# A bidirectional gated recurrence: one score product per level for both directions, and a head walked as one unit

## The chip, the cores and the metric

The kernel runs on one core of one Trainium2 chip. The metric is the device time of one execution in microseconds; lower is better. The whole inference step is one program; the change touches one stage of it, the recurrent mixer of layer 1.

## What is computed

A two-layer backbone over 1280 tokens (256 of context, 1024 latent). Layer 1's mixer projects the normed tokens to q, v, two forget gates (forward, backward) and an output gate; each of 8 heads of 128 channels runs a gated linear recurrence in both directions. In the reference (cut):

```python
def gla_chunk_scan(q, k, v, log_f, s0):
    lower = jnp.tril(jnp.ones((REC_CHUNK, REC_CHUNK), dtype=bool))
    def step(S, inp):
        qc, kc, vc, gc = inp
        b = jnp.cumsum(gc, axis=2)
        inter = jnp.einsum('bhtd,bhde->bhte', qc * jnp.exp(b), S)
        rel = jnp.where(lower[None, None, :, :, None],
                        b[:, :, :, None, :] - b[:, :, None, :, :], -jnp.inf)
        scores = jnp.einsum('bhtd,bhsd,bhtsd->bhts', qc, kc, jnp.exp(rel))
        intra = jnp.einsum('bhts,bhse->bhte', scores, vc)
        ...
o_fw, s_fw = gla_chunk_scan(q, k_fw, v, lf_fw, s0_fw)
o_bw, s_bw = gla_chunk_scan(flip(q), flip(k_bw), flip(v), flip(lf_bw), s0_bw)
o = o_fw + flip(o_bw)
o = o * lax.rsqrt(jnp.mean(o * o, axis=-1, keepdims=True) + EPS)
o = o * r_onorm_g * silu(zg);  out = o @ r_w_out
```

## The kernel before

Tokens are ten tiles of 128. A head's channels lie on the 128 partitions and the 1280 tokens along the free axis, so an operation over a whole head is 128x1280 and one over every other half-block is 128x640.

The scores of a 128-token tile are a 128x128 matrix, built by levels. At level 64, 32, 16 and 8 each block of 2h tokens has a query half and a key half; both are scaled by exponentials of prefix sums relative to the border between them, one product per tile gives all pairs, and a mask picks those that belong to the level. The 8x8 blocks on the diagonal are a last product with keys and queries of their own (`DK`, `DQ`). The backward direction has its own prefix sums and swaps the halves. So a direction has five score products (`L64`, `L32`, `L16`, `L8`, `DK`), each of ten matmuls into three PSUM banks `rec_pg` (four, four and two tiles), and each moved by VectorE under a mask into `AT` (lines 2547, 2551/2552 and 2555). A sixth product, `INTER`, gives the ten keys-times-values matrices from which VectorE rolls the state along the tiles (`states`, line 2428); its keys are transposed first (`kt`, line 2268), through ScalarE copies to `kT`. An item goes through `pre` (VectorE subtracts reference sums, then ScalarE takes exponentials), `post` (VectorE multiplies by q or k), `prod` (TensorE), `fin` (VectorE eviction).

After both directions `prod_o` (lines 2276 to 2278) forms the output, 30 matmuls; `fin_o` evicts it, `norm` squares it on ScalarE and reduces on VectorE, `y` scales it, `prod_y` (line 2282) transposes it, and `fin_y` (line 2590) writes it out to DRAM.

TensorE also projects the next head meanwhile. A projection is 25 steps (`p`, 0 to 24) of eight matmuls, 128x256: five steps for q, five for each gate, ten for v and the output gate. The steps rotate over three PSUM banks `pz`: step i waits until ScalarE has copied step i-3. The copy of step i-1 is what ScalarE does at the place of step i in the order.

The order is one hand-written list, `rec_order`, of tokens; every engine walks the same list and does its part of each token. Nothing overtakes on an engine: where an engine waits inside a token, all its later tokens stand behind it. Before, the list is made of two units per head, one for each direction. The gates of the next unit (`sig`, `fk`, `logf`, `scan`, `etot`: sigmoid by exp, ln, exp; logarithm; prefix sums; exponentials of the totals) run inside the present unit. Exp and Ln each need a table load on ScalarE when they alternate. In the last head, which has no projection to feed, 28 half products of the output projection (`w`) fill places.

The scan, whose length matters here (the restart mask makes 64-token prefix sums; `X8` is the clamped one for the diagonal blocks; for d=1 both are turned into suffix sums):

```python
steps.link(dve, TS(r4, z, FLOOR, None, ALU.max))
steps.give(nc.vector.tensor_tensor_scan(X[:, :], restart[:, :], z, 0.0, ALU.mult, ALU.add))
steps.link(dve, nc.vector.tensor_tensor_scan(X8[:, :], restart[:, :], r4, 0.0, ALU.mult, ALU.add))
```

Of the kernel before, what the change touches and what calls it, by code (L numbers as in the profile page):

```python
# [2058 lines left out]
def rec_order():  # L2059

    def unit(h, d, ps, tail):
        nh, nd = (h, 1) if d == 0 else (h + 1, 0)
# [1 line left out]
        following = lambda *kinds: [(nh, (k, nd)) for k in kinds if nh < RH]
        proj = lambda i: [((h, ("p", n - NP_STEPS)) if n >= NP_STEPS else (h + 1, ("p", n))) for n in ps[i] if n >= NP_STEPS or h + 1 < RH]
        o = here(*([("z_last",)] if h == RH - 1 and d == 0 else [])) + here(("post", d, L64)) + proj(0) + here(("prod", d, L64), ("pre", d, L32), ("post", d, INTER), ("kt", d)) + proj(1)
        o += here(("pre", d, L16), ("post", d, L32), ("fin", d, L64)) + proj(2)
        o += here(("prod", d, L32), ("pre", d, L8), ("post", d, L16)) + following("sig")  # L2070
        o += here(("fin", d, L32)) + proj(3) + here(("prod", d, INTER), ("pre", d, DK), ("post", d, L8), ("pre", d, DQ))
        o += here(("fin", d, INTER)) + following("fk") + proj(4) + here(("prod", d, L16), ("post", d, DK), ("post", d, DQ))
        o += following("logf") + here(("fin", d, L16)) + proj(5) + here(("prod", d, L8))
        o += here(("fin", d, L8)) + proj(6) + here(("prod", d, DK))
        if d == 0:
            return o + proj(8) + following("scan") + here(("fin", d, DK)) + following("etot") + proj(7) + [(nh, ("pre", nd, L64)), (nh, ("pre", nd, INTER))]
        last = h == RH - 1
        if last:
            halves = [(h, ("w", n, c, k)) for n, c in ((0, 0), (0, 1), (1, 0), (1, 1)) for k in range(RH - 1)]
            for before, part in ((L64, halves[0:20]), (L16, halves[20:24])):  # L2080
                x = o.index((h, ("prod", 1, before)))
                o[x:x] = part
# [717 lines left out]
```

## Time and profile before

| | us |
|---|---|
| time, median of 3 runs (4145.16 to 4153.25) | 4147.64 |
| span of the profiled execution | 4147.0 |
| recurrence stage, first projection to the last `prod_y` | 1996.8 to 3080.4 |
| one head in the middle, `prod_y` to `prod_y` | 128.4 |
| stage 1990 to 3086: PE / VectorE / ScalarE busy | 1034.7 / 857.2 / 530.3 |

The profile gives the execution's span alone and no device time of its own; the span is taken for its time and lies 0.6 us under the median. A timeline row gives the start of a group of like instructions, its length, the engine, line, operation and operands, how many there were, and in brackets the idle time before it with what ended it. One float32 matmul is two instructions on PE, so ten matmuls read x20; a transpose is one. The end of an instruction is later than the start of the next where they overlap, so work is counted here from start to start.

### The profile page before, as it was taken

The numbers are of one execution on the slowest core, as the hardware profiler recorded it, in microseconds if no ns is written. First come the engines' busy times: TensorE is split into PE (matmuls) and PEld (weight loads), VectorE is DVE, ScalarE is ACT, GpSimd is POOL, SyncE is SP. The second block draws the span as 40 slices with busy tenths as digits, with TensorE's granted clock in tenths as the row PEclk, the third lists the DMA queues.
The fourth block names the chain that finished last, engine by engine and source line by source line (L and its number), as shares of the span: only waits on it lengthen the run. The fifth ranks groups of instructions, "written<-read, shape, count | busy, mean of one in ns | idle before, by whom it ended". The sixth has DMA issues, their size and how long they took to land. (4 is left out here: it accounts for less than half of the span.)

```text
span 4147.0 us, 56349 instructions
## 1 busy us (share of the span) xinstructions
PE 3888.1 (94%) x24035; PEld 3136.3 (76%) x24035; DVE 1740.8 (42%) x2860; ACT 1139.7 (27%) x2164; POOL 201.2 (5%) x237
## 2 busy tenths in 40 slices
PE   7999989999799999999899999999879699999998
PEld 3444456654599999997788888888854599999997
DVE  3325457745411111111468788888875411111112
ACT  4010135533211011110444555445534211011112
POOL 1010000000000000000000000000000000000000
PEclk9999989999899999999899999999989899999999
DMA  5432010023888888887210100100223688888886
GB/s 191 142 124 76 16 51 1 1 88 112 279 266 260 258 257 258 252 257 246 67 29 29 30 29 17 35 29 25 81 86 116 208 267 260 258 255 259 254 254 237
DMA packets 507896, 617.88 MB, mean 149 GB/s; under 512 B 17282, under 2 KB 467508, under 8 KB 501632
## 3 DMA queue, kind: packets, MB, share of 16 engines
q1 hardware_dynamic: 482400, 518.89, 38.6%
q0 software_dynamic: 21984, 84.77, 7.3%
q10 hardware_dynamic: 3264, 10.63, 0.6%
q8 instruction: 191, 3.13, 0.3%
q14 instruction: 57, 0.47, 0.0%
HBM read 561.08 MB, written 53.15 MB: 148 GB/s over the span
## 5 line engine op out<-in xcount | busy, mean ns | idle before, releaser
L1866 PEld LDWEIGHTS moe_pgu<-step_hnT,expert_w 128*128 128x128 f32 x8192 | 1115.3, 190 | 20.3 <-issue 20.3
L1866 PE MATMUL moe_pgu<-step_hnT,expert_w 128*128 128x160 f32 x8192 | 1123.4, 300 | 7.1 <-DVE moe_hT L2013 4.0
L2013 DVE TENSOR_TENSOR moe_hT<-moe_sg,moe_pgu 128x160 f32<-128x160 f32 x256 | 81.9, 321 | 970.4 <-PE moe_pgu L1866 960.3
L1878 PE MATMUL moe_pol<-expert_w,moe_hT 128*128 128x256 f32 x2048 | 457.5, 381 | 2.4 <-DVE moe_hT L2013 1.0
L1934 ACT ACTIVATE moe_sg<-moe_pgu 128x160 f32<-128x160 f32 x256 | 77.5, 303 | 1307.4 <-PE moe_pgu L1866 1295.6
L2217 PE MATMUL l_psm<-step_hnT,rec_w 128*128 128x256 f32 x1920 | 425.7, 380 | 3.5 <-ACT l_zc L2300 1.9
L1878 PEld LDWEIGHTS moe_pol<-expert_w,moe_hT 128*128 128x128 f32 x2048 | 383.2, 190 | 59.0 <-DVE moe_hT L2013 9.9
L2217 PEld LDWEIGHTS l_psm<-step_hnT,rec_w 128*128 128x128 f32 x1920 | 362.1, 191 | 51.6 <-ACT l_zc L2300 2.3
L2221 PE MATMUL l_psm<-rec_w,step_hnT 128*128 128x256 f32 x1280 | 282.4, 379 | 0.0
L2221 PEld LDWEIGHTS l_psm<-rec_w,step_hnT 128*128 128x128 f32 x1280 | 240.4, 190 | 31.3
L2025 DVE SCALAR_TENSOR_TENSOR moe_ol<-moe_pol,step_gates,moe_gate_f 128x512 f32<-128x512 f32 x64 | 48.0, 750 | 434.6 <-PE moe_pol L1878 434.6
L2258 PE MATMUL rec_pg<-rec_ring 128*128 128x128 f32 x1600 | 195.7, 280 | 27.6 <-DVE rec_tot L2434 22.0
L2258 PEld LDWEIGHTS rec_pg<-rec_ring 128*128 128x128 f32 x1600 | 189.8, 195 | 40.5 <-issue 32.5
L533 PE MATMUL hin_psm<-step_hnT,hin_w 128*128 128x512 f32 (+1 forms) x576 | 215.4, 530 | 2.7 <-DVE step_hnT L637 2.7
L533 PEld LDWEIGHTS hin_psm<-step_hnT,hin_w 128*128 128x128 f32 x576 | 108.9, 193 | 110.0 <-issue 87.4
L1916 ACT ACTIVATE step_hnT<-moe_pxt,step_modcol 128x128 f32<-128x128 f32 x288 | 108.2, 456 | 177.1 <-PE moe_pxt L1839 177.1
L2555 DVE COPY_PREDICATED rec_AT<-rec_maskb,rec_pg 128x512 f32<-128x512 uint8 (+1 forms) x192 | 109.9, 626 | 47.0 <-PE rec_pg L2258 45.5
L1797 POOL DMA_INDIRECT scratch_xm<-moe_ol,step_idx x31 | 49.1, 1585 | 1444.5 <-DVE moe_ol L2025 1444.5
L1888 PE MATMUL moe_poc<-expert_w,moe_hT 128*32 128x256 f32 x2048 | 117.2, 381 | 0.0
L1122 PE MATMUL att_to_ps<-step_ident,l0a_p 128*128 128x128 f32 x672 | 100.1, 287 | 12.1 <-issue 11.0
L1183 DVE TENSOR_REDUCE att_nmax<-att_s_ps 128x1 f32<-128x1280 f32 (+1 forms) x80 | 99.1, 1273 | 27.3 <-PE att_s_ps L1104 26.8
L1122 PEld LDWEIGHTS att_to_ps<-step_ident,l0a_p 128*128 128x128 f32 x672 | 73.0, 144 | 42.0 <-issue 29.6
(445 smaller groups left out, 4436.4 us busy)
## 6 DMA issues: line engine op xcount, KB each, us to landing
expert_w<-in_moe_w_gu SPq DMA_DIRECT2D x256, 1024.0 KB, 10.5
expert_w<-in_moe_w_down SPq DMA_DIRECT2D x128, 1024.0 KB, 13.4
late_w<-in_mod_w POOLq DMA_DIRECT2D x24, 1024.0 KB, 5.2
rec_w<-in_r_w_in SPq DMA_DIRECT2D x40, 512.0 KB, 4.0
scratch_xm<-op_x ACTq DMA_DIRECT2D x20, 512.0 KB, 2.6
scratch_xn<-op_xn POOLq DMA_DIRECT2D x20, 512.0 KB, 5.4
mod_w<-in_mod_w SPq DMA_DIRECT2D x8, 1024.0 KB, 16.5
op_mod<-in_mod_w SPq DMA_DIRECT2D x8, 1024.0 KB, 8.4
```

The costliest lines, as they stand in the source:

```text
L533: m = nc.tensor.matmul(psm[j % NPS][:, 0:n * P], w[:, i % 2, k, parts(i)[part], :], hnT[:, k, t0 * P:(t0 + n) * P], start=(k == 0), stop=( ...
L1122: m = nc.tensor.transpose(bank("t", i, g)[:, n * P:(n + 1) * P], p[:, i % 2, r, a * P:(a + 1) * P], S["ident"][:, :])
L1183: nc.vector.tensor_reduce(nmax[:, x:x + 1], s_ps[:, r, 0:nk * P], AX_X, ALU.max, negate=True).then_inc(maxed, 1)
L1866: m = nc.tensor.matmul(pgu[2 * (f % 2) + part][:, :], w[j][:, k, (f % 2) * P:(f % 2 + 1) * P], ring[:, k, e % 8, :], start=(k == 0), stop= ...
L1878: m = nc.tensor.matmul(pol[q // 2][:, (q % 2) * SW:(q % 2 + 1) * SW], hT[:, k, 0:CL], w[8 + q][:, k, :], start=(k == 0), stop=(k == KD - 1))
L1888: m = nc.tensor.matmul(poc[32 * q:32 * q + CP, :], hT[:, k, CL:CC], w[8 + q][:, k, :], start=(k == 0), stop=(k == KD - 1), tile_position=( ...
L1916: r = nc.scalar.activation(dst, src, ACT.Identity, bias=mc[:, layer, 3, c, k:k + 1], scale=mc[:, layer, 4, c, k:k + 1])
L2013: nc.vector.tensor_tensor(hT[:, f, :], sg[:, f % 2, :], pgu[2 * (f % 2) + 1][:, :], ALU.mult).then_inc(multiplied, 1)
L2217: m = nc.tensor.matmul(pz[i % 3][:, 0:2 * P], w[:, k, n // NZU, :], hnT[:, k, c0:c0 + 2 * P], start=(k == 0), stop=(k == KD - 1))
L2221: m = nc.tensor.matmul(pz[i % 3][:, 0:2 * RD], hnT[:, k, t * P:(t + 1) * P], w[:, k, 3:5, :].rearrange("p a c -> p (a c)"), start=(k == 0) ...
L2258: into_banks(h, (d, i), lambda o, t: nc.tensor.matmul(o, kb[:, t * P:(t + 1) * P], qb[:, t * P:(t + 1) * P], start=True, stop=True))
L2555: last = nc.vector.copy_predicated(at, maskb[:, j:j + 1, :].broadcast_to([P, nt, P]), src)
```

## The change

`rec_order` is rewritten: a head is one unit. The items become `D0`, `D1` (diagonal blocks forward, backward), `B0`, `B1` (the level 64 of either direction), `I0`, `I1` (state keys) and one `L32`, `L16`, `L8` each for both directions. In a block, the query half of one direction is the key half of the other, so both directions' keys fit in one buffer and both directions' queries in another; one product gives the pairs above and below the diagonal and one mask takes both. `B0` and `B1` share buffers and are multiplied once, as `prod B1`. There are six score products and evictions per head instead of ten. `AT` is zeroed by GpSimd each head, so that the first eviction can be a masked copy. Prefix sums, totals and keys get a copy per direction; the backward `scan 1` runs behind `prod I0` of its own head. The three sigmoids of the next head (two gates and q) are batched by function on ScalarE. The ring of buffers has seven places instead of five. SyncE's `next_loads` waits for the last scan as well.

```diff
-USES = [(d, i) for d in range(2) for i in (L64, L32, INTER, L16, L8, DK)] + ["o", "yT"]
+D0, B0, I0, B1, I1, L32, L16, L8, D1 = range(9)
+KEYS = {D0: 0, B0: 2, B1: 2, I0: 4, I1: 4, L32: 5, L16: 0, L8: 2, D1: 5}
+QUERIES = {D0: 1, B0: 3, B1: 3, L32: 6, L16: 1, L8: 3, D1: 6}
+USES = [D0, I0, B1, I1, L32, L16, L8, D1, "o", "yT"]
...
+        o += here(("prod", D0), ("pre", I0), ("post", B0), ("fin", D0)) + proj(2) + here(("g_clamp",), ("post", I0), ("kt", 0)) + proj(1)
+        o += here(("prod", I0), ("s_e", "g"), ("scan", 1), ("etot", 1), ("pre", B1), ("s_l", "g"), ("s_x", "g"), ("fin", I0), ("pre", I1)) + proj(5)
+        o += here(("post", B1), ("gate",), ("prod", B1), ("pre", L32), ("post", I1), ("fin", B1)) + proj(2) + here(("kt", 1)) + proj(1)
+        o += here(("prod", I1), ("post", L32), ("pre", L16), ("fin", I1)) + proj(2) + begun(6)
+        o += here(("prod", L32), ("post", L16), ("pre", L8), ("fin", L32)) + proj(2) + begun(8)
+        o += here(("prod", L16), ("post", L8), ("pre", D1), ("fin", L16)) + following(("clamp", 0), ("clamp", "q")) + proj(2) + begun(8)
+        o += following(("clamp", 1), ("s_e", 0), ("s_e", "q"), ("s_e", 1))
+        o += here(("prod", L8), ("post", D1)) + following(("s_l", 0), ("s_l", "q"), ("s_l", 1)) + here(("fin", L8)) + following(("s_x", 0)) + proj(3) + begun(6)
+        o += following(("s_x", "q"), ("s_x", 1), ("fk", 0)) + here(("prod", D1)) + following(("q_sig",), ("logf", 0)) + here(("fin", D1)) + following(("fk", 1)) + proj(1)
+        o += here(("prod_o",)) + following(("scan", 0), ("etot", 0), ("pre", D0), ("pre", B0), ("logf", 1)) + here(("fin_o",))
+        o += proj(2) + here(("norm",)) + following(("post", D0)) + here(("y",)) + proj(1) + here(("prod_y",), ("fin_y",)) + proj(1)
...
             sp.wait_ge(yT_ready, 3 * (RH - 1))
+            sp.wait_ge(x_ready, 2 * RH)
             next_loads(sp)
...
+                if h:
+                    full(pool, h - 1, "o")
+                nc.gpsimd.memset(AT[:, :, :], 0.0).then_inc(at_zero, 1)
...
+                    if item in (D0, D1):
+                        rq = ring[:, QUERIES[item], :]
+                        nc.scalar.activation(rk, rq, ACT.Exp, scale=-1.0)
+                        nc.scalar.activation(rq, rq, ACT.Exp).then_inc(exped, 1)
...
+                        for d in range(2):
+                            xb = blocks(X[:, d, :], hh)
+                            ref = wide(reference(X[:, d, :], d, hh), hh)
+                            TT(blocks(rk, hh)[:, :, d, :], xb[:, :, d, :], ref, ALU.subtract)
+                            last = TT(blocks(rq, hh)[:, :, qhalf(d), :], xb[:, :, qhalf(d), :], ref, ALU.subtract)
...
-                            last = nc.vector.copy_predicated(at, maskb[:, j:j + 1, :].broadcast_to([P, nt, P]), src)
+                            last = nc.vector.copy_predicated(at, mask, src)
```

What stands in a row now on ScalarE, first place: the copies of projection steps around the backward scan of a head. `l_qvg<-l_psm 128x256` is such a copy (line 2322); the first one here is that of step 1, the three of the last row those of steps 2 to 4. `rec_etot` is `etot 1`, lines 2384/2385 the exponentials of `B1`, 2352 and 2357 the Ln and Exp of the output gate's sigmoid, 2387/2388 those of `I1`.

```order
L2322 ACTIVATE l_qvg<-l_psm 128x256
L2347 ACTIVATE rec_ring<-rec_ring 128x1280
L2365 ACTIVATE rec_etot<-rec_tot 128x20
L2384 ACTIVATE rec_ring<-rec_X 128x10x64
L2385 ACTIVATE rec_ring<-rec_ring 128x10x64
L2352 ACT_TABLE_LOAD
L2352 ACTIVATE rec_ring<-rec_ring 128x1280
L2357 ACT_TABLE_LOAD
L2357 ACTIVATE rec_ring<-rec_ring 128x1280
L2387 ACTIVATE rec_ring<-rec_X 128x10x64
L2388 ACTIVATE rec_ring<-rec_ring 128x10x64
L2322 ACTIVATE l_qvg<-l_psm 128x256 x3
```

Before, the same engine at the backward scan of a head: `rec_etot` waits for the scan, and copies (line 2300) stand close on both sides.

```order
L2348 ACT_TABLE_LOAD
L2348 ACTIVATE l_zc<-l_zc 128x1280
L2300 ACTIVATE l_zc<-l_psm 128x256 x4
L2351 ACT_TABLE_LOAD
L2351 ACTIVATE rec_etot<-rec_tot 128x20
L2300 ACTIVATE l_zc<-l_psm 128x256 x2
L2367 ACTIVATE rec_ring<-rec_X 128x10x64
```

What moved: ten instructions, among them the wait for the scan and a gate's sigmoid that was elsewhere, now stand between two copies in a row.

ScalarE, second place, at the end of a head: from the totals of the next head's forward scan to the square of the output (line 2400). Lines 2372/2373 are the exponentials of the next `D0`, 2384/2385 of its `B0`, 2361 is `logf 1`, 2324/2325 the copies of a v-and-gate step (here of steps 20 and 21, with the number of the PSUM tile), 2402/2403 the norm's Ln and Exp.

```order
L2365 ACTIVATE rec_etot<-rec_tot 128x20
L2372 ACTIVATE rec_ring<-rec_ring 128x1280
L2373 ACTIVATE rec_ring<-rec_ring 128x1280
L2384 ACTIVATE rec_ring<-rec_X 128x10x64
L2385 ACTIVATE rec_ring<-rec_ring 128x10x64
L2361 ACT_TABLE_LOAD
L2361 ACTIVATE rec_gates<-rec_gates 128x1280
L2324 ACTIVATE l1_qvg<-l1_psm0 128x128
L2325 ACTIVATE l1_qvg<-l1_psm0 128x128
L2324 ACTIVATE l1_qvg<-l1_psm1 128x128
L2325 ACTIVATE l1_qvg<-l1_psm1 128x128
L2400 ACTIVATE rec_ring<-rec_y 128x1280
```

Before, at the same place:

```order
L2351 ACTIVATE rec_etot<-rec_tot 128x20
L2328 ACTIVATE rec_ring<-rec_ring 128x1280
L2336 ACTIVATE rec_ring<-rec_ring 128x1280
L2382 ACTIVATE rec_ring<-rec_y 128x1280
L2384 ACT_TABLE_LOAD
```

What moved: the two sigmoid ends between the totals and the square are gone from here, and four exponentials, a table load, a Ln and two steps' copies have come in.

## Rows read from the trace of the kernel before

**Rows 1.** Windows: stretch, length, PE, PEld, DVE, ACT, POOL busy, PEclk, DMA share, GB/s.

```profile
2460.00:2590.00 130.00, 125.35 (x738) 113.13 (x739) 107.06 (x147) 66.59 (x100) 1.61 (x3) 1.00 0.09 28
```

**Rows 2.** Groups of the stage 1990 to 3086: score products and masked evictions.

```profile
L2258 PE MATMUL rec_pg<-rec_ring 128*128 128x128 f32 x1600 | 195.7, 280 | 27.6 <-DVE rec_tot L2434 22.0 <-DVE rec_AT L2555 4.2 <-DVE rec_ring L2534 1.0
...
L2555 DVE COPY_PREDICATED rec_AT<-rec_maskb,rec_pg 128x512 f32<-128x512 uint8 (+1 forms) x192 | 109.9, 626 | 47.0 <-PE rec_pg L2258 45.5
```

**Rows 3.** Timeline of PE in one head of the middle, `prod_y` to `prod_y`.

```profile
2460.76 1.31 PE L2282 MATMUL rec_pg<-step_ident,rec_y 128*128 128x128 f32 x10 [1.37 <-DVE rec_y L2584]
2461.90 10.53 PE L2221 MATMUL l_psm<-rec_w,step_hnT 128*128 128x256 f32 x48
...
2475.72 2.39 PE L2258 MATMUL rec_pg<-rec_ring 128*128 128x128 f32 x20
2477.95 0.60 PE L2268 MATMUL l_psm<-step_ident,rec_ring 128*128 128x128 f32 x4
...
2479.51 7.07 PE L2217 MATMUL l_psm<-step_hnT,rec_w 128*128 128x256 f32 x32
...
2574.01 0.38 PE L2276 MATMUL rec_pg<-rec_zv,rec_AT 128*128 128x128 f32 x2
...
2580.71 7.07 PE L2221 MATMUL l_psm<-rec_w,step_hnT 128*128 128x256 f32 x32
2589.15 1.31 PE L2282 MATMUL rec_pg<-step_ident,rec_y 128*128 128x128 f32 x10 [1.37 <-DVE rec_y L2584]
```

**Rows 4.** Timeline of DVE in the same head: operations that begin and follow the chains.

```profile
2464.67 0.82 DVE L2533 TENSOR_TENSOR rec_ring<-rec_ring,l_zc 128x640 f32<-128x640 f32 x1
...
2494.60 0.17 DVE L2414 MEMSET rec_St<- 128x128 f32 x1 [2.08 <-PE rec_pg L2253]
...
2498.73 1.49 DVE L2461 TENSOR_TENSOR rec_ring<-rec_ring,l_zc 128x1280 f32<-128x1280 f32 x1
...
2508.85 0.83 DVE L2469 TENSOR_SCALAR rec_ring<-l_zc 128x1280 f32<-128x1280 f32 x1
...
2521.82 0.18 DVE L2478 COPY rec_tot<-rec_X 128x20 f32<-128x20 f32 x1
...
2564.66 0.68 DVE L2551 TENSOR_TENSOR rec_dtmp<-rec_pg,rec_maskf 128x512 f32<-128x512 f32 x1
...
2568.61 0.89 DVE L2467 TENSOR_SCALAR rec_kk<-rec_ring,rec_oml 128x1280 f32<-128x1280 f32 x1
```

**Rows 5.** Timeline of ACT in the same head: a copy, a table load, an activation.

```profile
2465.56 0.28 ACT L2302 ACTIVATE rec_zv<-l_psm 128x128 f32<-128x128 f32 x1 [3.56 <-PE l_psm L2221]
...
2490.20 1.28 ACT L2344 ACT_TABLE_LOAD   x1
2491.49 1.27 ACT L2344 ACTIVATE l_zc<-rec_ring 128x1280 f32<-128x1280 f32 x1
```

**Rows 6.** Timeline of PE: the first work after idle stretches, and its usual length.

```profile
319.17 6.49 PE L755 MATMUL cv_psu<-l0h_uT,cv_fwd 128*96 128x512 f32 x8 [5.06 <-PEq L80]
325.49 3.60 PE L755 MATMUL cv_psh<-l_filt,cv_fwd 128*96 128x512 f32 x8
...
484.06 0.63 PE L953 MATMUL qkv_ptq<-step_ident,qkv_z 128*128 128x128 f32 x4 [3.27 <-ACT l0a_kT L987]
...
3003.68 4.41 PE L2258 MATMUL rec_pg<-rec_ring 128*128 128x128 f32 x20 [5.72 <-DVE rec_tot L2434]
```

**Rows 7.** Timeline of PE and SPq: start, first and last head.

```profile
1996.84 45.13 PE L2217 MATMUL l_psm<-step_hnT,rec_w 128*128 128x256 f32 x208 [1.60 <-PEq L80]
...
2203.97 1.31 PE L2282 MATMUL rec_pg<-step_ident,rec_y 128*128 128x128 f32 x10 [1.37 <-DVE rec_y L2584]
...
2986.02 1.29 SPq L1224 DMA_DIRECT2D l_zc<-in_r_w_out  x3
...
3014.03 2.74 PE L2247 MATMUL l_psm<-l_zc,step_hnT 128*128 128x512 f32 x6
...
3080.40 2.40 PE L2282 MATMUL rec_pg<-step_ident,rec_y 128*128 128x128 f32 x10 [7.26 <-DVE rec_y L2584]
```

More of the change, by code:

```diff
@@ L2059, in rec_order, with head @@
 def rec_order():
-    def unit(h, d, ps, tail):
-        nh, nd = (h, 1) if d == 0 else (h + 1, 0)
+    def head(h):
+        last = h == RH - 1
         here = lambda *toks: [(h, t) for t in toks]
[L2066 to L2082, printed above, removed]
-        o += ([] if last else [(nh, ("q",))]) + here(("g",)) + ([] if last else [(nh, ("q_ln",))]) + here(("g_ln",), ("fin", d, DK))
-        o += [(h + 1, ("p", n)) for n in tail[0] if not last] + (halves[24:] if last else []) + here(("prod_o",))
-        o += following("scan", "etot") + ([] if last else [(nh, ("q_sig",))]) + here(("g_sig",), ("fin_o",)) + here(("gate",), ("norm",))
-        o += [(h + 1, ("p", n)) for n in tail[1] if not last]
-        o += ([] if last else [(nh, ("pre", nd, L64)), (nh, ("pre", nd, INTER))])
-        return o + here(("y",), ("prod_y",), ("fin_y",)) + [(h + 1, ("p", n)) for n in tail[2] if not last]
@@ L2090, in rec_order @@
-    first = lambda *ns: [(0, ("p", n)) for n in ns]
-    o = first(*range(11)) + [(0, ("q",)), (0, ("q_ln",)), (0, ("sig", 0)), (0, ("fk", 0))] + first(11) + [(0, ("logf", 0))]
-    o += first(12, 13) + [(0, ("scan", 0)), (0, ("q_sig",)), (0, ("etot", 0))] + first(*range(14, 18))
-    o += [(0, ("pre", 0, L64)), (0, ("pre", 0, INTER))]
+        following = lambda *toks: [] if last else [(h + 1, t) for t in toks]
+        steps = iter(range(NP_STEPS))
+        proj = lambda n: [] if last else [(h + 1, ("p", next(steps))) for _ in range(n)]
@@ new lines, in head @@
+        assert last or next(steps, None) is None
+        assert not last or next(halves, None) is None
+        return o
+    start = lambda *ns: [(0, ("p", n)) for n in ns]
+    at = lambda *toks: [(0, t) for t in toks]
+    o = start(*range(11)) + at(("clamp", 0), ("clamp", "q"), ("s_e", 0), ("s_e", "q")) + start(11) + at(("s_l", 0), ("s_l", "q"), ("s_x", 0), ("s_x", "q"))
+    o += start(12) + at(("fk", 0), ("q_sig",), ("logf", 0)) + start(13) + at(("scan", 0), ("etot", 0)) + start(14, 15) + at(("pre", D0), ("pre", B0))
@@ L2094, in rec_order @@
+    o += start(16) + at(("clamp", 1), ("s_e", 1), ("s_l", 1), ("s_x", 1)) + start(17) + at(("post", D0), ("fk", 1), ("logf", 1)) + start(*range(18, NP_STEPS))
     for h in range(RH):
-        ps0 = [[0], [1], [2], [3], [4], [5], [], [9, 10], [6, 7, 8]]
-        if h == 0:
-            ps0[0:2] = [[NP_STEPS + n for n in range(18, 21)], [NP_STEPS + n for n in range(21, NP_STEPS)] + [0, 1]]
-        o += unit(h, 0, ps0, None) + unit(h, 1, [[11], [12], [13], [14], [15], [16], []], [[17, 18, 19], [20, 21], [22, 23, 24]])
+        o += head(h)
@@ L2478, in step @@
[L2478 removed]
+                    d = tok[1]
+                    z, c8, x = gates[:, d, :], ring[:, CLAMP_BUF[d], :], X[:, d, :]
+                    dve.wait_ge(log_f, 2 * h + d + 1)
+                    steps.link(dve, TS(c8, z, FLOOR, None, ALU.max))
+                    steps.give(nc.vector.tensor_tensor_scan(x, restart[:, :], z, 0.0, ALU.mult, ALU.add))
+                    steps.link(dve, nc.vector.tensor_tensor_scan(X8[:, :], restart[:, :], c8, 0.0, ALU.mult, ALU.add))
```

443 lines of the change are left out of this document (228 added, 215 removed).

## The prediction

> **What bounds the kernel now.** I read the windows first, then the groups of the stage, then the timelines of all engines over one head. In the 130 us of the window, PE is busy for 125.4, VectorE for 107.1, ScalarE for 66.6 [rows 1]: PE sets the pace, VectorE is close behind. One head takes 128.39 us, from 2460.76 to 2589.15, and the waits in between are of about 1 us [rows 3]. From start to start, a product of ten matmuls costs 2.23 us (2475.72 to 2477.95), a transposition 1.56 (to 2479.51), a projection step 3.46 ((10.53 - 0.17) / 3), `prod_o` 6.70 (2574.01 to 2580.71), `prod_y` 1.14 [rows 3]. So a head has 25 x 3.46 + 12 x 2.23 + 2 x 1.56 + 6.70 + 1.14 = 124.2 us of PE work, and 4.2 of waits.
>
> **What is removed.** Four score products per head: 4 x 2.23 = 8.9 us of PE, which leaves 115.3. Four masked evictions on VectorE: three instructions of 626 ns each [rows 2], 1.7 net of overlap, 6.9 per head. The subtractions of the three shared levels become twelve half-width ones (0.74 each from start to start) for six full ones (1.4), +0.5. ScalarE's exponentials keep their sum: two full ones for four halves. ScalarE saves four of twelve table loads (1.28 each [rows 5]). VectorE lands near 100 us a head, ScalarE near 61. By sums PE would still be the bound, with 71 us less over eight heads. But sums don't see the order: the list decides which engine waits, so I walk one middle head along it, t = 0 at the start of `prod_y`.
>
> **Chain A, from `prod_y` to projection step 5.** VectorE ends `fin_y` at 3.9 (2460.76 to 2464.67) [rows 3, 4]. `pre I0` and `post B0`, three half-width operations [rows 4], 6.2. PE starts `prod D0` at 1.14 + 3.46 = 4.6; its eviction ends at 7.9. `g_clamp` 8.6, `post I0` (four halves) 11.7. Then the backward scan, which was inside the forward unit before: 2508.85 to the end of the totals at 2522.00 is 13.15 us [rows 4], so 24.8. `etot 1` over ScalarE and back 25.3, `pre B1` 26.1. ScalarE: two half exponentials 27.5; table load and Ln 1.28 + 1.27 + gaps [rows 5] 30.1; table load and Exp 32.6; the two halves of `I1` (VectorE had `states`, 4.13 from 2494.60 to 2498.73 [rows 4], and `pre I1` ready at 30.8) 33.9; only now the copy of step 2, 34.2. PE has 1.14 + 3.46 + 2.23 + 2 x 3.46 + 1.56 + 3.46 + 2.23 + 2 x 3.46 = 27.9 us of work until it wants step 5, which needs that copy's bank. It **waits 6.3 us**. Nothing covers this: `prod B1` stands behind step 5 in PE's list.
>
> **PE's own run.** From step 5 to the end of step 15: 11 x 3.46 + 4 x 2.23 + 1.56 = 48.5, t = 82.7. The three sigmoids of the next head stand behind the copy of step 15 on ScalarE: copy, three Exp, load and three Ln, load and the first of three Exp end at 94.6; VectorE's `fk 0` and `q_sig` follow, 99.4. PE starts `prod D1` at 82.7 + 4 x 3.46 + 2.23 = 98.8, and its first bank is out at 99.9, half a microsecond later: near a tie. `fin D1` 3.95 (2564.66 to 2568.61) [rows 4] plus its masked copies, 104.0.
>
> **Chain B, from `fin D1` to the next `prod_y`.** `fk 1` 3.3 us, 107.3. `scan 0` 6.6, half of the backward one, 113.9. `etot 0` 114.4, `pre D0` 115.9. ScalarE: two whole exponentials 118.3, `B0`'s halves 119.6, load and Ln of `logf 1` 122.1, the copies of steps 20 and 21 (two of 0.28 each [rows 5], overlapping) 123.0, and only then the square, 124.3, though VectorE has handed over the output at 118.4. VectorE: reduction, scaling, gate product 127.5; `post D0`, two whole ones, 130.3; `y` 131.9. PE has finished step 22 at 118.0, waits for the copy of step 20 until 122.6, ends step 23 at 126.1 and **waits 5.8 us** for `y`.
>
> **The period is 132.0 us, against 128.39: +3.6.** PE loses 16.7 us to waits where it lost 4.2, which is more than the 8.9 that it was spared. Where the 1 us waits of before went doesn't matter; these two are late next.
>
> **What a wait of this length does to PE.** After 5.06 us idle, eight matmuls took 6.49 us where the same take 3.60; after 5.72 idle a product took 4.41, where a usual one shows 2.39 [rows 6, 3]. After 3.27 us idle, four transposes took 0.63, as usual [rows 6]. That is close to twice as long, so the work ran at the lower of the clock's two levels, 1.2 GHz for 2.4. So the 6.3 us before step 5 should cost a further 1.9 to 2.9 us on the path; I take 2.0, the nearer row. The second pair of waits (4.6 and 5.8) costs nothing if the slow stretch falls into step 23, and up to 1.9 if it falls into `prod_y` and `D0`; I take 0.5. Period 134.5. The Trainium skill, page "TensorE: Matmul & The Clock Gate", section on oscillation, says that idle gaps which come back in every iteration put the array back to half rate each time; that speaks against this change, and by it both places would pay, 136.5 or so a head. The trace agrees for gaps above 5 us and shows no cost at 3.27.
>
> GpSimd's clearing of `AT` has no row. It starts behind the issue of the head's output DMA, and `fin D0` wants it near 6.2. The nearest whole-head operation is ScalarE's, 1.27 us [rows 5], which just fits; at twice that it costs 1.2. I take 0.
>
> **Head 0.** All 25 steps now run before `prod D0`: 86.4 us from 1996.84 [rows 7], and steps 16, 19 and 20 wait 1.9, 2.1 and 0.4 for copies that stand behind head 0's own scan, exponentials and sigmoid. `prod D0` at 2087.7, and 127.3 later `prod_y` at 2215.0, against 2203.97 [rows 7]: +11.0; with the slow restart before step 5, +13.
>
> **Last head.** No projections, so it runs at VectorE's pace. SyncE now asks for the output projection's weights only after the last scan, t = 24.8; before, the first `w` ran 28.0 us after the request (2986.02 to 3014.03) [rows 7]. It can run at about 50 to 53, and `prod L32` stands behind six of them, about 1 us late; the last six delay `prod D1` by 5. Walked through, the head takes 97.0 from `prod_y` to `prod_y`, against 3080.40 - (2203.97 + 6 x 128.39) = 106.1: -9.1. PE is sparse there and partly at half rate, in both kernels; I take -8, between -10 and -5.
>
> **Sum.** 13 + 6 x (134.5 - 128.39) - 8 = +41.7. The profiled span of 4147.0 is 0.6 under the median, so the times are comparable: 4147 + 42 = **4189 us**.
>
> **Rivals.** (1) *The waits stay, the clock stays full.* 11.0 + 6 x 3.6 - 9.1 = +23.6: 4171. For it: PE is densely busy before each wait, unlike at 3003.68. Against: 319.17. (2) *PE stays the bound, the kernel gets faster.* If nobody waits, 8 x 8.9 = 71 us go: 4076. The mechanism is a chain A of under 27.9 us and a chain B that ends before PE's 118 + 3.5. What speaks for it is that each engine's sum is far below the period; against it the 13.15 us of scan and four table loads or Exp/Ln in series, each from a row. The sign turns where A and B together are 3.6 us shorter than walked (6.1 with the slow clock): an error of 5% in 68 us. The Trainium skill, "Trace Analysis" (section on identifying the most-contended engine), says to optimise the engine of highest occupancy first; by it this change takes 71 us off. The window agrees that PE is that engine, but it has no slot for an order. (3) *The chains are some 3 us shorter*: within 8 us of now. (4) *Both restarts and the clearing cost their upper bound*: 132.0 + 2.9 + 1.9 + 1.2 = 138.0, +57.7 for six, 14 for head 0, -7: about 4212.
>
> **Chances.** Forecast 0.50, (1) 0.23, (2) 0.06, (3) 0.09, (4) 0.12. A measurement of this kernel tells 0.2%, 8.3 us, from no change. Faster by more takes (2) and a quarter of (3), 0.08; the same 0.07; slower 0.85. The range goes from 4150 (rival 1 with the chains 3 us a head shorter) to 4214; some 0.11 lies under it, some 0.07 above. The stages ahead of and behind the recurrence are untouched.
>
> **What would show it.** In the profile after: PE's steps 3 and 4 together, then an idle of 6 us ended by ScalarE's copy; `scan 1` followed by a solid chain on ScalarE; a wait of 4 to 6 us before `prod_y` put down to VectorE's `y`; the square starting later than the end of `fin_o` by 4 us; heads 132 to 137 us apart; masked evictions 144 instead of 192, whatever the time. Wrong would be: a head below 128, waits before step 5 below 3 us, or VectorE busy in more than 90% of a head, which would make it the bound instead of the order.

## The result

| | before | after |
|---|---|---|
| time, median of 4 runs each, us | 4146.9 | 4204.3 |
| ratio, 95% interval | | 1.0136 (1.0122 to 1.0151) |
| span of the profiled execution | 4147.0 | 4203.1 |
| recurrence stage, first projection to last `prod_y` | 1083.6 | 1141.2 |
| one head in the middle | 128.4 | 136.5 |

The kernel is 1.36% slower, 57 us, and the recurrence stage alone accounts for it: it is 57.6 us longer. TensorE has less to do than before and takes longer. First the groups of the whole execution: the score products are x960 instead of x1600 [rows 2]. The masked evictions are 144, x120 and x24 on `rec_dtmp`, where the kernel before had 240: the x192 of [rows 2] and two groups of x24 that multiply by the mask (lines 2547 and 2551). The change does what it says.

```profile
L2276 PE MATMUL rec_pg<-rec_ring 128*128 128x128 f32 x960 | 117.1, 278 | 13.1 <-DVE rec_ring L2556 13.1
...
L2587 DVE COPY_PREDICATED rec_AT<-rec_maskb,rec_pg 128x512 f32<-128x512 uint8 (+1 forms) x120 | 70.3, 631 | 105.7 <-PE rec_pg L2276 105.0
L2584 DVE COPY_PREDICATED rec_dtmp<-rec_maskb,rec_pg 128x512 f32<-128x512 uint8 (+1 forms) x24 | 15.3, 638 | 9.6 <-PE rec_pg L2276 7.9
```

The window of one head, `prod_y` to `prod_y`, with the columns of [rows 1]:

```profile
2491.51:2628.05 136.54, 121.61 (x651) 107.82 (x651) 99.31 (x133) 59.03 (x86) 2.79 (x4) 0.95 0.09 27
```

The shares of the three busy engines have fallen: VectorE 99.3 of 136.5, ScalarE 59.0, PE 121.6. PE's own work at the full clock would be 115.3; some of the 121.6 is slow matmuls, as PEclk 0.95 says where [rows 1] has 1.00. No engine bounds this head; the order does. PE's timeline over it, to set beside [rows 3], gives the two places:

```profile
2491.51 1.58 PE L2300 MATMUL rec_pg<-step_ident,rec_y 128*128 128x128 f32 x10 [3.82 <-DVE rec_y L2612]
2492.89 5.07 PE L2239 MATMUL l_psm<-rec_w,step_hnT 128*128 128x256 f32 x16
2497.80 2.39 PE L2276 MATMUL rec_pg<-rec_ring 128*128 128x128 f32 x20
...
2508.50 3.62 PE L2235 MATMUL l_psm<-step_hnT,rec_w 128*128 128x256 f32 x16
...
2514.19 7.07 PE L2235 MATMUL l_psm<-step_hnT,rec_w 128*128 128x256 f32 x32
2527.36 13.57 PE L2235 MATMUL l_psm<-step_hnT,rec_w 128*128 128x256 f32 x48 [6.10 <-ACT l_qvg L2322]
2540.76 2.39 PE L2276 MATMUL rec_pg<-rec_ring 128*128 128x128 f32 x20
...
2618.96 5.26 PE L2239 MATMUL l_psm<-rec_w,step_hnT 128*128 128x256 f32 x16 [4.50 <-ACT l_qvg L2325]
2628.05 1.58 PE L2300 MATMUL rec_pg<-step_ident,rec_y 128*128 128x128 f32 x10 [3.82 <-DVE rec_y L2612]
```

Steps 3 and 4 (2514.19) are followed by 6.10 us of nothing. Steps 5 to 7 then take 13.57, where x48 took 10.53 [rows 3]. At the head's end step 23 waits 4.50 and takes 5.26 for a usual 3.62, `prod_y` waits 3.82, and step 24 (2492.89) takes 5.07. The clock in the first wait and behind it, against a stretch in the middle of the head:

```profile
2521.30:2526.50 5.20, 0.00 (x0) 0.00 (x0) 4.68 (x10) 5.16 (x6) 0.00 (x0) 1.00 0.39 113
2527.00:2533.00 6.00, 5.64 (x13) 4.54 (x14) 5.93 (x9) 0.76 (x3) 0.00 (x0) 0.50 0.00 0
...
2561.00:2568.00 7.00, 7.00 (x43) 6.43 (x43) 6.90 (x11) 0.81 (x2) 0.00 (x0) 1.00 0.01 2
```

PEclk, the granted clock, is 1.00 for most of the wait, 0.50 behind it, the 1.2 GHz level, and 1.00 in the middle, with 13 matmul instructions in 6 us and 43 in 7.

Why step 5 waits stands on ScalarE's timeline. From the totals of the backward scan (`rec_etot`) on, it waits once, for 1.09 us, and then works from 2519.17 to 2527.76 without a gap; the three copies are last in the row:

```profile
2517.85 0.22 ACT L2365 ACTIVATE rec_etot<-rec_tot 128x20 f32<-128x20 f32 x1 [7.33 <-DVE rec_tot L2491]
2519.17 0.74 ACT L2384 ACTIVATE rec_ring<-rec_X 128x640 f32<-128x640 f32 x1 [1.09 <-DVE rec_ring L2528]
...
2520.55 1.28 ACT L2352 ACT_TABLE_LOAD   x1
2521.84 1.27 ACT L2352 ACTIVATE rec_ring<-rec_ring 128x1280 f32<-128x1280 f32 x1
2523.13 1.28 ACT L2357 ACT_TABLE_LOAD   x1
2524.42 1.27 ACT L2357 ACTIVATE rec_ring<-rec_ring 128x1280 f32<-128x1280 f32 x1
2525.60 0.72 ACT L2387 ACTIVATE rec_ring<-rec_X 128x640 f32<-128x640 f32 x1
...
2526.85 0.91 ACT L2322 ACTIVATE l_qvg<-l_psm 128x256 f32<-128x256 f32 x3
```

The 7.33 us at its front is ScalarE waiting for VectorE's scan; the copy of step 2, whose result had long been in PSUM, stood behind that wait.

At the head's end VectorE waits for the square. Its timeline, then ScalarE's:

```profile
2614.43 0.15 DVE L2604 COPY rec_pace<-rec_pace 128x1 f32<-128x1 f32 x1
2620.58 1.49 DVE L2607 TENSOR_REDUCE rec_ms<-rec_ring 128x10 f32<-128x1280 f32 x1 [5.99 <-ACT rec_ring L2400]
```

```profile
2615.87 1.28 ACT L2361 ACT_TABLE_LOAD   x1
2617.17 1.27 ACT L2361 ACTIVATE rec_gates<-rec_gates 128x1280 f32<-128x1280 f32 x1
...
2619.28 1.26 ACT L2400 ACTIVATE rec_ring<-rec_y 128x1280 f32<-128x1280 f32 x1
```

The output was handed over at 2614.58 (2614.43 + 0.15); the square started 4.7 us later, behind the exponentials of `B0`, `logf 1` and four copies.

### The profile page after: what moved, and what is told of

Read it like the earlier page. It is cut to its first block and busy times, and to the rows that moved or that the text cites. A ratio compares the mean times of both kernels' runs of the same rounds, so it can differ in the third digit from the quotient of the medians.

```text
span 4203.1 us, 54821 instructions
## 1 busy us (share of the span) xinstructions
PE 3864.5 (92%) x23395; PEld 3101.0 (74%) x23395; DVE 1688.2 (40%) x2765; ACT 1094.9 (26%) x2086; POOL 210.8 (5%) x245
## 5 line engine op out<-in xcount | busy, mean ns | idle before, releaser
L2235 PE MATMUL l_psm<-step_hnT,rec_w 128*128 128x256 f32 x1920 | 445.2, 392 | 44.3 <-ACT l_qvg L2322 42.7
L2235 PEld LDWEIGHTS l_psm<-step_hnT,rec_w 128*128 128x128 f32 x1920 | 375.2, 198 | 99.8 <-issue 47.2
L2239 PE MATMUL l_psm<-rec_w,step_hnT 128*128 128x256 f32 x1280 | 308.1, 401 | 33.6 <-ACT l_qvg L2325 31.5
L2239 PEld LDWEIGHTS l_psm<-rec_w,step_hnT 128*128 128x128 f32 x1280 | 255.8, 204 | 76.1 <-ACT l_qvg L2325 36.8
L2276 PEld LDWEIGHTS rec_pg<-rec_ring 128*128 128x128 f32 x960 | 116.7, 195 | 17.5 <-DVE rec_ring L2556 13.4
L2276 PE MATMUL rec_pg<-rec_ring 128*128 128x128 f32 x960 | 117.1, 278 | 13.1 <-DVE rec_ring L2556 13.1
L2587 DVE COPY_PREDICATED rec_AT<-rec_maskb,rec_pg 128x512 f32<-128x512 uint8 (+1 forms) x120 | 70.3, 631 | 105.7 <-PE rec_pg L2276 105.0
```

What stands on the lines that cost most here:

```text
L2235: m = nc.tensor.matmul(pz[i % 3][:, 0:2 * P], w[:, k, n // NZU, :], hnT[:, k, c0:c0 + 2 * P], start=(k == 0), stop=(k == KD - 1))
L2239: m = nc.tensor.matmul(pz[i % 3][:, 0:2 * RD], hnT[:, k, t * P:(t + 1) * P], w[:, k, 3:5, :].rearrange("p a c -> p (a c)"), start=(k == 0) ...
L2276: into_banks(h, item, lambda o, t: nc.tensor.matmul(o, kb[:, t * P:(t + 1) * P], qb[:, t * P:(t + 1) * P], start=True, stop=True))
```

## The experiments

Theory: the two places above set the period (the row of small tasks on ScalarE and VectorE, not the work of an engine), and the slow clock behind each wait adds to it. The rivals were that PE's work still sets the period, that its idle time would swallow any change there, and that the slow clock costs nothing. All kernels differ from the changed one only as shown. "Period" is the mean distance of `prod_y` over six heads, "stage" runs from the first projection to the last `prod_y`.

| kernel | time, us | ratio to before | period | stage |
|---|---|---|---|---|
| before | 4146.9 | | 128.4 | 1083.6 |
| after | 4204.3 | 1.0136 | 136.5 | 1141.2 |
| steps 4, 22, 23 twice | 4187.1 | 1.0093 (1.0076 to 1.0110) | 133.6 | 1118.7 |
| the same and half a step | 4183.7 | 1.0081 (1.0064 to 1.0098) | 133.3 | 1115.7 |
| products twice | 4271.4 | 1.0297 (1.0280 to 1.0314) | 145.3 | 1208.5 |
| copies first | 4137.7 | 0.9980 (0.9969 to 0.9991) | 126.5 | 1071.3 |
| gate later | 4184.5 | 1.0098 (1.0081 to 1.0115) | 133.3 | 1121.9 |
| square first | 4159.7 | 1.0028 (1.0016 to 1.0041) | 129.9 | 1093.5 |
| both | 4099.4 | 0.9883 (0.9866 to 0.9899) | 121.2 | 1032.9 |
| norm first | 4089.0 | 0.9864 (0.9847 to 0.9880) | 120.0 | 1025.8 |
| output first | 4102.0 | 0.9892 (0.9875 to 0.9908) | 121.5 | 1036.2 |

The part of the span outside the stage varies from 3060 to 3069 us between these kernels though its code is the same, so where two times differ by a few us, period and stage say more than the time.

### Does PE's work count? The products twice

```diff
+                    times = 2 if item in (B1, L32, L16, L8) else 1
-                    into_banks(h, item, lambda o, t: nc.tensor.matmul(o, kb[:, t * P:(t + 1) * P], qb[:, t * P:(t + 1) * P],
-                                                                      start=True, stop=True))
+                    into_banks(h, item, lambda o, t: [nc.tensor.matmul(o, kb[:, t * P:(t + 1) * P], qb[:, t * P:(t + 1) * P],
+                                                                       start=True, stop=True) for _ in range(times)][-1])
```

> The products of the levels B1, L32, L16 and L8 are computed twice by TensorE (8.9 us more a head), which puts back the TensorE time that the change took out of these levels, and nothing else. Theory (TensorE's own run from step 5 to the product D1 lies on the path that repeats from head to head): the period of a head grows by nearly all of it, 7 to 8 times 8.9 us, 4266 to 4275 us. It follows that the removed product work was worth that much to the change, and the waits took back more. Rival (TensorE idles 15 to 20 us a head, and that swallows the added work): 4204, no change.

The period grew by 8.7 us for the 8.9 added (a mean of six heads that took 143.6 to 146.4), and the stage by 67.3. PE idles in each head and still pays for nearly every microsecond put between step 5 and `prod D1`: with both waits fixed by other engines, that run lies between them and is part of the path. So the removed products were worth their full 8.9 us a head; the change took back 17.

### More work in the waits

```diff
-                for k in range(KD):
+                for k in [k for _ in range(2 if h and n in (4, 22, 23) else 1) for k in range(KD)]:
```

> Steps 4, 22 and 23 of the next head's projection are computed twice in heads 1 to 7 (three times 16 more matmuls a head: 10.4 us of TensorE work that nothing needs), so that TensorE has no idle time over some 3 us before step 5, step 23 and prod_y. Theory (the order of the small tasks sets the period, and the slow clock behind the waits adds 4.5 us a head): the work goes into waits that are there anyway and the clock stays full, so the period of a head falls from 136.5 to about 132.0, and the kernel from 4204 to about 4172 us (7 times 4.5 less). Rival (the slow clock costs nothing, the chain through VectorE and ScalarE is late anyway): no change, 4204. Second rival (TensorE's work sets the period): 10.4 us more in each head, up to 4277.

With 10.4 us a head more to do, the kernel is 17 us faster. So PE's work at these places isn't the bound, and the slow clock does cost. But only 3.0 of the 4.5 us came back. PE's timeline shows why: steps 3, 4 and 4 again (2508.59) at full speed, and steps 5 to 7 behind a wait of 2.80 in three heads of this one kernel.

```profile
2256.31 10.60 PE L2235 MATMUL l_psm<-step_hnT,rec_w 128*128 128x256 f32 x48 [2.80 <-ACT l_qvg L2322]
...
2508.59 10.53 PE L2235 MATMUL l_psm<-step_hnT,rec_w 128*128 128x256 f32 x48
2521.92 12.17 PE L2235 MATMUL l_psm<-step_hnT,rec_w 128*128 128x256 f32 x48 [2.80 <-ACT l_qvg L2322]
...
2655.53 13.61 PE L2235 MATMUL l_psm<-step_hnT,rec_w 128*128 128x256 f32 x48 [2.80 <-ACT l_qvg L2322]
```

The same wait of 2.80 us cost nothing, 1.64 and 3.08 us (against 10.53), where I had counted on nothing; in the other heads the slow work was step 24. The first of these heads took 132.03 us, the walked 132.0; the other two 133.61 and 135.05. The mean of the six is 133.6. The second kernel adds half a step, eight matmul instructions, to shorten this wait (cut, against the changed kernel):

```diff
-                for k in range(KD):
+                more = h > 0 and n == 4
+                ks = (list(range(KD // 2)) if more else []) + list(range(KD)) * (2 if h and n in (4, 22, 23) else 1)
+                for j, k in enumerate(ks):
...
-                                             start=(k == 0), stop=(k == KD - 1))
+                                             start=(k == 0), stop=(k == KD - 1 or (more and j == KD // 2 - 1)))
```

> As the kernel with steps 4, 22 and 23 computed twice, and the first half of step 4 once more (8 further matmuls, 1.73 us a head), so that of the wait of 2.8 us before step 5, which still showed a slow restart (12.17 us for three steps that take 10.53), 1.1 us are left. Theory (the walked period of 132.0 us is right, and what remained of the excess was the slow restart): step 5 runs at the full clock, the period falls from 133.6 to 132.0, 4187 - 7 times 1.6 = about 4176 us. Rival (the added matmuls delay something): 4187 or more, up to 4199.

The medians differ by 3.4 us and the runs overlap (4176.9 to 4186.5 against 4181.8 to 4187.9), and the period only fell from 133.6 to 133.3, so the expectation for the whole was wrong. The timeline (its lines are numbered two higher) has both cases side by side: one of its six heads, from 2488.10 to 2620.14, and the start of the next.

```profile
2488.10 1.31 PE L2302 MATMUL rec_pg<-step_ident,rec_y 128*128 128x128 f32 x10 [1.91 <-DVE rec_y L2614]
...
2522.41 10.60 PE L2237 MATMUL l_psm<-step_hnT,rec_w 128*128 128x256 f32 x48 [1.07 <-ACT l_qvg L2324]
...
2620.14 1.45 PE L2302 MATMUL rec_pg<-step_ident,rec_y 128*128 128x128 f32 x10 [1.92 <-DVE rec_y L2614]
2621.39 5.20 PE L2241 MATMUL l_psm<-rec_w,step_hnT 128*128 128x256 f32 x16
```

Steps 5 to 7 are at full speed in all heads, and this head takes 132.04 us, again the 132.0 that was walked. In the other five (133.55 to 133.59) a slow stretch fell into `prod_y` and step 24 instead, as at 2621.39, 5.20 for 3.62, behind a wait of only 1.92. The order gives 132.0; the rest of the period is slow restarts, and what triggers them isn't the length of the last wait alone.

### The copies ahead of the backward sums

```diff
-        o += here(("prod", I0), ("s_e", "g"), ("scan", 1), ("etot", 1), ("pre", B1), ("s_l", "g"), ("s_x", "g"), ("fin", I0), ("pre", I1)) + proj(5)
+        o += here(("prod", I0), ("s_e", "g")) + proj(2) + here(("scan", 1), ("etot", 1), ("pre", B1), ("s_l", "g"), ("s_x", "g"), ("fin", I0), ("pre", I1)) + proj(3)
```

> Only the order is changed: the two projection steps 3 and 4 stand ahead of the scan and the sums of direction 1 instead of behind the task pre I1, so that ScalarE copies their results before it waits for the exponentials of these sums. Theory: the wait of 6.1 us before step 5 goes, and with it the 3.0 us of half clock behind it, 9.1 us in each of seven heads: about 4140 us, back at or below the kernel before. Rival (the sums that now come later make the state task I1 late, and VectorE, busy 79 %, takes the same time elsewhere): within 10 us of 4204.

As expected, and a little more: 10.0 us a head for 9.1, and with all of the change's other work in place the kernel is a little faster than before. PE runs steps 3 to 7 without an idle entry, and `prod B1` follows:

```profile
2482.28 17.43 PE L2235 MATMUL l_psm<-step_hnT,rec_w 128*128 128x256 f32 x80
2499.55 2.39 PE L2276 MATMUL rec_pg<-rec_ring 128*128 128x128 f32 x20
```

Each copy runs a place behind its step, so what moved on ScalarE are the copies of steps 2 and 3, 0.38 us each, to ahead of the wait for the sums. They cost the sums nothing: ScalarE had been idle there for 7.33 us.

### Only the gate's sigmoid behind the copies

```diff
-        o += here(("prod", I0), ("s_e", "g"), ("scan", 1), ("etot", 1), ("pre", B1), ("s_l", "g"), ("s_x", "g"), ("fin", I0), ("pre", I1)) + proj(5)
+        o += here(("prod", I0), ("s_e", "g"), ("scan", 1), ("etot", 1), ("pre", B1), ("fin", I0), ("pre", I1)) + proj(2) + here(("s_l", "g"), ("s_x", "g")) + proj(3)
```

> Of the changed kernel, only ScalarE's Ln and Exp of the output gate's sigmoid (two table loads of 1.28 and two operations of 1.27 us) move from ahead of the exponentials of I1 to behind the copies of steps 2 and 3; the wait for the backward sums stays ahead of these copies. Theory (the wait before step 5 is the length of ScalarE's whole chain ahead of the copy of step 2): the copy comes 5.1 us earlier, the wait shrinks from 6.1 to about 1.0 and its slow restart of 3.0 goes, 8.1 us in each of seven heads: about 4147 us, the kernel before. Rival (the backward sums alone make the copy late): the wait stays above 3 us, 4180 or more.

A miss: the wait shrank by 1.6 us, not by 5.1.

```profile
2512.58 0.74 ACT L2387 ACTIVATE rec_ring<-rec_X 128x640 f32<-128x640 f32 x1 [3.48 <-DVE rec_ring L2533]
...
2514.36 12.08 PE L2235 MATMUL l_psm<-step_hnT,rec_w 128*128 128x256 f32 x48 [4.54 <-ACT l_qvg L2322]
```

The first row is ScalarE, the second PE. Where the sigmoid stood, ScalarE now waits 3.48 us for `pre I1`, which on VectorE stands behind `fin I0`. Two chains ran side by side into the same copy, 5.1 us of sigmoid on ScalarE and 3.5 of states on VectorE, and taking one away uncovered the other. The number is the rival's, but not its reason: neither the sums alone nor the sigmoid alone makes the copy late.

### The square ahead of the next head's work

```diff
-        o += here(("prod_o",)) + following(("scan", 0), ("etot", 0), ("pre", D0), ("pre", B0), ("logf", 1)) + here(("fin_o",))
-        o += proj(2) + here(("norm",)) + following(("post", D0)) + here(("y",)) + proj(1) + here(("prod_y",), ("fin_y",)) + proj(1)
+        o += here(("prod_o",)) + following(("scan", 0), ("etot", 0), ("pre", D0)) + here(("fin_o",))
+        o += proj(2) + here(("norm",)) + following(("pre", B0)) + here(("y",)) + following(("post", D0)) + proj(1) + here(("prod_y",), ("fin_y",)) + proj(1) + following(("logf", 1))
```

> Only the order is changed: the head's Square is read from fin_o ahead of ScalarE's logf 1 and of pre B0, that is, logf 1 stands at the end of the head, pre B0 behind norm, and y ahead of post D0. Theory: the Square runs about 4.7 us earlier, VectorE's wait of 6.0 us for it shrinks to about 1.3, and prod_y and step 24 come earlier with it, the slow clock there among it: 5.9 to 7.3 us in each of seven heads, 4153 to 4163 us. Rival (the end of the head isn't on the path, since the wait before step 5 takes up what is won here): no change, 4204.

6.7 us a head, inside the forecast. Three tasks changed places (`logf 1`, `pre B0`, and `y` with `post D0`), and no run tells their shares apart. In the head from 2470.10 on PE is through with step 4 1.65 us earlier after `prod_y`, since step 24 runs at the full clock, and the chain to step 5 ends 0.43 later; so the wait there grows by 2.08 to 8.18. The slow restart behind it is smaller, not larger, 12.12 - 10.53 = 1.59. The windows, the first inside the wait and the second behind it, say why:

```profile
2506.38 12.12 PE L2235 MATMUL l_psm<-step_hnT,rec_w 128*128 128x256 f32 x48 [8.18 <-ACT l_qvg L2322]
```

```profile
2503.00:2506.30 3.30, 0.00 (x0) 0.00 (x0) 2.99 (x4) 3.29 (x6) 0.00 (x0) 0.50 0.00 0
2506.40:2509.60 3.20, 3.20 (x8) 2.58 (x9) 3.20 (x5) 0.38 (x2) 0.00 (x0) 0.52 0.00 0
```

The clock had fallen while PE was still waiting, and part of the slow stretch ran out there, where it costs nothing. PE worked at the lower level for 3.2 us, against some 6 in the changed kernel, whose clock was still at 1.00 until 0.9 us before its wait ended. Half of either, 1.6 and 3.0, is the price that was paid.

### Both, and two steps further

"Both" is the two edits together. "Norm first" moves `pre D0` behind `norm` too; against "both":

```diff
-        o += here(("prod_o",)) + following(("scan", 0), ("etot", 0), ("pre", D0)) + here(("fin_o",))
-        o += proj(2) + here(("norm",)) + following(("pre", B0)) + here(("y",)) + following(("post", D0)) + proj(1) + here(("prod_y",), ("fin_y",)) + proj(1) + following(("logf", 1))
+        o += here(("prod_o",)) + following(("scan", 0), ("etot", 0)) + here(("fin_o",))
+        o += proj(2) + here(("norm",)) + following(("pre", D0), ("pre", B0)) + here(("y",)) + following(("post", D0)) + proj(1) + here(("prod_y",), ("fin_y",)) + proj(1) + following(("logf", 1))
```

> Both reorderings at once: steps 3 and 4 ahead of the backward sums, and the square ahead of logf 1 and pre B0. Theory (the two chains are in series within a head, each with its own wait): the savings add up, from 126.5 us a head with the copies first to 119.8, 4137.7 - 7 times 6.7 = about 4091 us, 1.3 % below the kernel before. TensorE then has 115.3 us of work in a head and waits some 3 before prod_y. Rival (they share one slack, so that the second saves nothing on top of the first, since TensorE's own run is next): 4130 to 4138.

> As both at once, and pre D0 too moves behind norm, so that ScalarE takes the square straight after the totals, ahead of the exponentials of the next D0. Theory: y comes a little earlier again (two exponentials of 1.2 us each leave its chain, their cost returns at prod D0, which has some 3 us to spare): period 117 to 120, about 4075 to 4091 us. Rival (prod D0 now waits for its exponentials and post D0): not faster than both at once, 4091 to 4105.

The savings of the two places do add up in sign, 126.5 to 121.2, though 5.3 of the expected 6.7 us came: a wait of 1.17 us before a later step and one of 3.30 before `prod_y` are left. With the norm first it is 120.0, 1.36% under the kernel before. Its window and the end of its chain:

```profile
2441.32:2561.34 120.02, 116.71 (x650) 104.81 (x650) 99.09 (x133) 61.68 (x89) 2.80 (x4) 0.99 0.10 30
```

```profile
2463.83 17.84 PE L2235 MATMUL l_psm<-step_hnT,rec_w 128*128 128x256 f32 x80
...
2561.34 1.31 PE L2300 MATMUL rec_pg<-step_ident,rec_y 128*128 128x128 f32 x10 [2.68 <-DVE rec_y L2612]
```

PE is busy for 116.7 of 120.0, with five steps in one unbroken run. Still it doesn't bound the whole head. Two other heads of this kernel show it, one with a slow step 24 and one without:

```profile
2202.66 5.05 PE L2239 MATMUL l_psm<-rec_w,step_hnT 128*128 128x256 f32 x16
...
2597.98 3.72 PE L2235 MATMUL l_psm<-step_hnT,rec_w 128*128 128x256 f32 x16 [1.17 <-ACT l_qvg L2322]
```

The first (from 2201.25) loses 1.43 us to the low clock and has no wait before a later step; the second (from 2561.34) loses nothing and waits 1.17 there for ScalarE's copy. `prod B1` starts 40.19 and 40.20 us after `prod_y`, and the heads take 120.03 and 120.02. So from `prod_y` to `prod B1` the chain through the other engines still decides, and a slow restart inside its slack is free; 2.68 us of wait for `y` are left at the end. The kernel does the same work as the changed one, 115 us faster.

"Output first" copies and squares the output ahead of the next head's forward scan; `square` is the first half of ScalarE's `norm`. Against "norm first" (cut):

```diff
-        o += here(("prod_o",)) + following(("scan", 0), ("etot", 0)) + here(("fin_o",))
-        o += proj(2) + here(("norm",)) + following(("pre", D0), ("pre", B0)) + here(("y",)) + following(("post", D0)) + proj(1) + here(("prod_y",), ("fin_y",)) + proj(1) + following(("logf", 1))
+        o += here(("prod_o",), ("fin_o",), ("square",)) + proj(2) + following(("scan", 0), ("etot", 0)) + here(("norm",)) + following(("pre", D0))
+        o += here(("y",)) + following(("pre", B0), ("post", D0)) + proj(1) + here(("prod_y",), ("fin_y",)) + proj(1) + following(("logf", 1))
...
-                elif kind == "norm":
+                elif kind == "square":
...
+                elif kind == "norm":
```

> As the kernel with the norm first, but the output (fin_o) is copied out and squared ahead of the next head's scan 0, since prod_o is done some 8 us before that scan ends; the square becomes a task of its own. Theory (the end of the head is a chain over VectorE, and PE is next): y comes about 3.5 us earlier than with the norm first, TensorE reaches prod_y almost without a wait, and the period falls from 120.0 to 116.5 to 118, the sum of TensorE's own work of 115.3 and small waits: 4089 - 7 times 2 to 3.5 = 4065 to 4075 us. Rival (the scan that is now 1.6 us later makes prod D0 wait): 4085 to 4095.

A miss, 13 us slower than with the norm first. I had taken `prod_o` to be done well before VectorE would come to it. VectorE's timeline shows it copying the output bank by bank as PE finishes them, 4.4 us from 2553.84 on for what takes 1.6 when all of it is ready, while the scan stands behind it:

```profile
2553.84 0.69 DVE L2603 COPY rec_y<-rec_pg 128x512 f32<-128x512 f32 x1 [0.17 <-PE rec_pg L2296]
2556.42 0.69 DVE L2603 COPY rec_y<-rec_pg 128x512 f32<-128x512 f32 x1 [1.89 <-PE rec_pg L2296]
2557.76 0.42 DVE L2603 COPY rec_y<-rec_pg 128x256 f32<-128x256 f32 x1 [0.65 <-PE rec_pg L2296]
```

These waits come to 2.7 us; the one that they replace, for the square, was 1.34 with the norm first, and the period is 1.5 longer. It is the mistake of the change itself in small: a task that must wait was put ahead of one that could run.

## Why the prediction was right

The forecast was 4189, +42 on the profiled span, in a range of 4150 to 4214; it came out at 4204, with the span 56 us up and the stage 57.6. The sign and the mechanism were right. The term that was too small is the slow clock. Both places paid, as the upper rival had it, and 4204 lies nearer to its 4212 than to the forecast.

- **Chain A.** 6.3 us of wait were walked, 6.10 measured, ended by the copy that was named. Where the walk of the whole period says 132.0, the head without a slow restart says 132.04.
- **The slow restart behind it.** This is the first mis-sized term. Taken 2.0, with 1.9 to 2.9 as its bounds; measured 13.57 - 10.53 = 3.04. The row I took it from is a product of 2.39 us in all [rows 6]; such a group can't show more than its own length of a slow stretch, and PEclk was still 0.50 until 2533, 5.6 us after the restart. The longer group in the same rows, 6.49 for 3.60, had shown 2.89.
- **The row that was misread.** From four transposes at their usual 0.63 after 3.27 us idle [rows 6] the prediction took that such a wait costs nothing. It stopped too early. The kernel before has, right behind them (the last two rows are the same operation, slow and usual):

```profile
485.40:488.60 3.20, 3.20 (x6) 1.49 (x5) 0.32 (x2) 0.41 (x2) 0.00 (x0) 0.50 0.14 41
486.73 1.91 PE L969 MATMUL qkv_psq<-qkv_w,step_hnT 128*128 128x512 f32 x2
489.02 1.02 PE L969 MATMUL qkv_psq<-qkv_w,step_hnT 128*128 128x512 f32 x2
```

  The clock fell over a microsecond after the restart. In head 0 of the same kernel a wait of 1.87 us was followed by two steps in 8.86 us for a usual 7.07. So the trace before gave no ground to take waits of 2 to 4 us for cheap, and the 0.5 for the second pair was too little.

```profile
2043.84 8.86 PE L2217 MATMUL l_psm<-step_hnT,rec_w 128*128 128x256 f32 x32 [1.87 <-ACT l_zc L2300]
```

- **The second pair of waits.** Step 23 waited 4.50 (walked 4.6). `prod_y` waited 3.82 for a walked 5.8, because step 23 too ran slowly, 5.26 for 3.62, and ended later; that part was absorbed, as said. (The 4 to 6 us named as a sign of it were missed by 0.2.) The second mis-sized term is what was put at 0.5: step 24 ran at the low clock after the wait for `y`, and VectorE's next task behind `fin D0` started 1.49 us later than walked (9.36 after `prod_y`, at 2500.87, for 7.87). 132.0 + 3.04 + 1.49 = 136.53, and 136.54 is the period.
- **What the page said.** I chose 134.5 over the figure by which both places pay. The Trainium skill, page "TensorE: Matmul & The Clock Gate", section on oscillation, holds that gaps that come back in every iteration put the array back to half rate each time; the trace agrees, with both places paying in every head, 136.54.
- **The near tie at `fin D1`** was one: its first copy waited 0.35 us.
- **The square** started 4.7 us after the output was handed over; "by 4 us" had been said.
- **The count of evictions.** 144 came, as named, but "instead of 192" left out the 48 that multiply by the mask; there were 240.
- **GpSimd's clearing** had no row before. It takes 1.19 us and ends at 2497.41, before `fin D0`'s first copy at 2498.96, so it is free:

```profile
2495.69 0.54 POOL L2218 DMA_DIRECT2D scratch_yr<-rec_ring  x1 [73.04 <-DVE rec_pace L2621]
2496.22 1.19 POOL L2212 MEMSET rec_AT<- 128x1280 f32 x1
```

- **Head 0**: +13 forecast, +14.5 measured (2218.43 against 2203.97). `prod D0` was 0.5 us off, but not for the reason given: only one wait of 1.90 us shows, and the 2.5 us for which two more waits had been walked are a slow restart of the nine steps behind it, 33.79 for a usual 31.3.
- **The last head**: -8 forecast, -5.4 measured (100.7 from `prod_y` to `prod_y` for 106.1). PE has few products there, with waits of 4.6 and 13.1 us between them, and runs them at 4.61 for 2.39. The later request for the output projection's weights, at 3064.06, stood where it was expected; the first step that needs them follows with no idle time before it:

```profile
3064.06 1.29 SPq L1224 DMA_DIRECT2D l_qvg<-in_r_w_out  x3
...
3086.66 2.74 PE L2265 MATMUL l_psm<-l_qvg,step_hnT 128*128 128x512 f32 x6
```

- **Sum**: 14.5 + 6 x 8.15 - 5.4 = +58.0, against the 57.6 of the stage; forecast 13 + 6 x 6.1 - 8 = +42.

Of the rivals, the one without a slow clock (4171) fell with the kernel whose waits were filled, and the one with PE as the bound (4076) fell here, but "norm first" came within 13 us of its time once the order was mended: 58 of the 71 us that it counts were there to be had, though not with PE as the bound. The one with chains 3 us a head shorter fell with the 132.03 and 132.04 us of the heads without a slow restart. The upper rival (4212) priced the restarts at 2.9 and 1.9, where 3.04 and 1.49 were measured, and the clearing at 1.2, which was free.

What stays open is when the clock falls: why the same 2.80 us before step 5 cost nothing, 1.64 and 3.08 in three heads of one kernel, and why, with half a step more, a slow stretch came behind the 1.92 us before `prod_y` in five heads and not in the sixth. The runs show that it isn't the last wait's length alone; no run here tells what else it is. That `prod_y`'s next wait could be shortened by making the next head's keys of direction 1 later wasn't tried, since they share a buffer with the exponentials of `D0`.
